# Encoder trunk on 8 cores: state space setup beside the first FFN, scan over 128 blocks of 16

**Profiler page.** How to read it: one execution, slowest core, us unless ns; L and a number is a source line. 1 busy time by engine, 2 the same in 40 slices (tenths; PEclk the granted TensorE clock), 3 DMA queues, 4 the chain that set the end, 5 groups by cost and what they waited for, 6 DMA issues and landing times.

```text
span 4421.1 us, 54569 instructions; the slowest of 8 cores (4390.2 to 4421.1 us)
## 1 busy us (share of the span) xinstructions
PE 3288.1 (74%) x18487; PEld 1642.2 (37%) x18777; DVE 1939.2 (44%) x3022; ACT 1356.0 (31%) x2877; POOL 519.9 (12%) x486
## 2 busy tenths in 40 slices
PE   7999990112000647699999787888879999899998
PEld 3444440112000213244446464645434444344444
DVE  5523344886777024233343343433453334443333
ACT  4211131004554013111145657565641112321111
POOL 0000000000000021000004444344420000000000
PEclk9999995555555568899999898989989999999999
DMA  4511203001000530522002222212132220142101
GB/s 120 84 21 18 36 1 63 15 29 53 0 0 4 139 67 1 86 36 36 10 10 28 31 26 30 30 21 34 20 63 43 36 36 24 21 85 36 34 4 77
DMA packets 188991, 166.84 MB, mean 38 GB/s; under 512 B 77042, under 2 KB 163250, under 8 KB 187700
## 3 DMA queue, kind: packets, MB, share of 16 engines
q0 software_dynamic: 115632, 103.82, 15.5%
q1 hardware_dynamic: 63876, 55.33, 4.3%
q10 hardware_dynamic: 9216, 4.20, 0.4%
HBM read 238.82 MB, written 23.07 MB: 59 GB/s over the span
## 4 chain that ended last, share of the span: by engine, by line
PE 63%; DVE 16%; issue 7%; ACT 6%; DMA 4%; POOL 2%; SPq 1%; DVEq 1%; ACTq 1%; POOLq 0%
PE ps L490 27%; PE ps L503 12%; PE ps L961 5%; PE ps L974 4%; PE ps L573 3%; DVE s_T L1830 3%; DVE s_Z L1837 2%; DVE s_T L1833 2%; PE ps L1533 1%; PE ps L1029 1%; PE ps L652 1%; PE ps L632 1%; POOL at_P L1250 1%; PE ps L936 1%; PE ps L361 1%
## 5 line engine op out<-in xcount | busy, mean ns | idle before, releaser
L490 PE MATMUL ps<-hT,ffn_wgu 128*128 128x512 bf16 x5520 | 1228.5, 381 | 61.5 <-DMA ffn_wd<-ffn_w_down 40.6
L490 PEld LDWEIGHTS ps<-hT,ffn_wgu 128*128 128x128 bf16 x5632 | 552.1, 98 | 728.3 <-issue 71.0
L515 ACT ACTIVATE ffn_sg<-ps 128x512 f32<-128x512 f32 x352 | 209.4, 597 | 1425.4 <-PE ps L490 1406.3
L534 DVE TENSOR_TENSOR ffn_act<-ffn_sg,ps 128x512 bf16<-128x512 f32 x352 | 241.1, 688 | 913.7 <-PE ps L490 895.7
L503 PE MATMUL ps<-ffn_act,ffn_wd 128*128 128x512 bf16 x2759 | 619.1, 379 | 5.2 <-DVE ffn_act L534 0.5
L543 DVE TENSOR_TENSOR xT<-xT,ps 128x512 f32<-128x512 f32 x512 | 346.5, 687 | 233.6 <-PE ps L503 233.0
L503 PEld LDWEIGHTS ps<-ffn_act,ffn_wd 128*128 128x128 bf16 x2816 | 271.6, 98 | 342.7 <-issue 23.3
L1530 PE MATMUL ps<-s_Uy,s_Tst 128*128 128x256 bf16 x64 | 25.3, 395 | 430.3 <-DMA s_Uy<-s_dh 430.3
L1250 POOL TENSOR_TENSOR at_P<-at_P,at_EB 128x512 bf16<-128x512 bf16 x256 | 292.7, 1165 | 279.7 <-ACT at_P L1171 279.0
L1582 ACT CAST s_Hist<-s_Z 128x64 bf16<-128x64 f32 x512 | 194.1, 540 | 190.1 <-DVE s_Z L1837 190.1
L1265 DVE TENSOR_TENSOR at_acc<-at_acc,ps 128x512 f32<-128x512 f32 (+2 forms) x160 | 137.0, 893 | 198.5 <-PE ps L1029 198.3
(11 more groups left out here) (201 smaller groups left out, 3559.8 us busy)
## 6 DMA issues: line engine op xcount, KB each, us to landing
ffn_wgu<-ffn_w_gate_up POOLq DMA_DIRECT2D x16, 1536.0 KB, 17.4
ffn_wgu<-ffn_w_gate_up POOLq DMA_DIRECT2D x16, 1280.0 KB, 14.6
ffn_wd<-ffn_w_down POOLq DMA_DIRECT2D x8, 1536.0 KB, 29.7
ffn_wd<-ffn_w_down POOLq DMA_DIRECT2D x8, 1280.0 KB, 21.5
xin<-x SPq DMA_DIRECT2D x16, 512.0 KB, 6.2
out<-xo SPq DMA_DIRECT2D x16, 512.0 KB, 2.7
at_wq<-attn_w_qkv POOLq DMA_DIRECT2D x24, 256.0 KB, 4.4
at_wk<-attn_w_qkv POOLq DMA_DIRECT2D x24, 256.0 KB, 4.7
```

The source lines that it names most:

```text
L490: ins = e.matmul(ps[:], wgu[:, c, half, cols(fi * 128, 128)], self.hT[:, c, cols(tb * TB, TB)], start=c == 0, stop=c == KC - 1)
L515: e.activation(self.sg[i % 2][:], k.of(("gate", n, gi, tb, fi))[:], AF.Silu).then_inc(k.sig("silu").tick(k.freed(("gate", n, gi, tb, fi), ...
L534: e.tensor_tensor(a[:, fi, :], self.sg[i % 2][:], k.of(("up", n, gi, tb, fi))[:], ALU.mult).then_inc(k.sig("gated").tick(k.freed(("up", n, ...
```

**Starting point.**

| what | value |
|---|---|
| time, median of 2 runs | 4483.01 us (4420.38 and 4545.63) |
| the profiled execution's own time | 4422.51 us |
| its span, slowest core | 4421.1 us (cores 4390.2 to 4421.1) |
| busy PE / DVE / ACT / POOL | 74% / 44% / 31% / 12% |
| mean granted TensorE clock, both dies | 0.861 and 0.862 |
| granted clock, 670 to 1000 us | 0.50 to 0.53 |
| granted clock, 330 to 640 us | 0.98 |

**Reference program.**

```python
def swiglu(h, w_gate_up, w_down):
    gate, up = jnp.split(h @ w_gate_up, 2, axis=-1)          # 1024 -> 2 x 2816
    return (jax.nn.silu(gate) * up) @ w_down                 # 2816 -> 1024

def _s5_direction(u, lam_re, lam_im, log_dt, b_re, b_im, c_re, c_im, reverse):
    # 64 groups of 16 channels, 64 complex states per group
    lam = lax.complex(lam_re, lam_im)
    dt = jnp.exp(log_dt)[:, None]
    lam_bar = jnp.exp(lam * dt)
    b_bar = ((lam_bar - 1.0) / lam)[..., None] * lax.complex(b_re, b_im)
    bu = einsum('bsgp,gnp->bsgn', u, b_bar)
    h_t = lam_bar * h_(t-1) + bu_t                           # associative scan, forward or reverse
    return jnp.einsum('gpn,bsgn->bsgp', c, hs).real

def s5_mixer(h, ...):
    y = y_fwd + y_bwd + d_skip * h
    g = jax.nn.gelu(y)
    val, gate = jnp.split(g @ w_glu, 2, axis=-1)
    return val * jax.nn.sigmoid(gate)
```

**Patch.**

- The matrices of S5 are no longer made in the S5 phase but beside FFN 0, eight chunks of four groups per half (`S5Setup`), hooked in behind each (group, position block) of the FFN, called a slot; the FFN now has six groups (4, 4, 4, 4, 4, 2), so 24 slots. GpSimd makes the angles, the discretised B and W; VectorE makes V; TensorE transposes W and computes the impulse response K of each group; ScalarE does sines, exponentials and copies. W, V and K go to DRAM, and T is made from K by overlapping DRAM to DRAM transfers, with no mask or add.
- Blocks have 16 positions: 128 scan steps in place of 256. A block's 256 inputs are two halves of 128 rows, so W, V and T take two matmul parts each, at 128 columns.
- Parameters come laid out for this by the host (`s5_lam`, `s5_ldt`, `s5_bc`).
- The input u goes from the normed tile to its blocked form within SBUF (64 transfers), and is not read again from DRAM. y still goes through DRAM, chunk by chunk.
- The four pieces of the GLU weights are all loaded after the last output matmul.

The core of the diff (blank lines and parts of functions left out; in `S5Setup` the removed lines of the old code that stand between are left out too):

```diff
+FGROUPS4 = [(0, 4), (4, 4), (8, 4), (12, 4), (16, 4), (20, 2)]
...
     def pool(self, e, w):
+        for gi in range(2):
+            self.weights(e, w, gi)
+        if self.side:
+            self.side.pool_begin(e, w)
+            for c in range(8):
+                self.side.pool_chunk(e, w, c, 0)
+                if c % 2:
+                    self.weights(e, w, 2 + c // 2)
+                self.side.pool_chunk(e, w, c, 1)
+            return
+        for gi in range(2, self.last + 1):
...
                     ins.then_inc(k.sig("down").tick((n, gi, tb, dc)), 1)
+                if self.side:
+                    self.side.pe_slot(e, w, gi * NTB + tb)
...
+class S5Setup:
...
     def sp(self, e, w):
...
+        k, dr = self.k, self.k.dr
+        w.wait_ge(k.sig("freq"), ("fnet0", "all"))
+        for to, name in ((self.LAM, "s5_lam"), (self.LDT, "s5_ldt"), (self.EX, "c_s5expo")):
+            e.dma_start(out=to[:], in_=dr[name]).then_inc(k.sig("su_consts").tick("all", by=16), 16)
+        for c in range(2):
+            self.load(e, w, c)
+        for c in range(8):
+            for d in range(2):
+                w.wait_ge(k.sig("su_dve"), ("V", c, d))
+                e.dma_start(out=k.s5_vd.ap()[c, d], in_=self.V[d][:].rearrange("p r g q -> p (r g q)")).then_inc(
+                    k.sig("su_Vd%d" % d).tick(c, by=16), 16)
+            for d in range(2):
+                w.wait_ge(k.sig("su_Wev"), (c, d))
+                e.dma_start(out=k.s5_wd.ap()[c, d], in_=self.Wst[:].rearrange("p r b g n -> p (r b g n)")).then_inc(
+                    k.sig("su_Wd").tick((c, d), by=16), 16)
+            for gh in range(2):
+                w.wait_ge(k.sig("su_Kev"), (c, gh))
+                for gi in range(4):
+                    e.dma_start(out=k.s5_kd.ap()[gh, c, gi], in_=self.Kst[gh][cols(32 * gi, 16), :]).then_inc(
+                        k.sig("su_Kd%d" % gh).tick(c, by=16), 16)
+            if c + 2 < 8:
+                self.load(e, w, c + 2)
+            if c:
+                self.toeplitz(e, w, c - 1)
+        self.toeplitz(e, w, 7)
+    def load(self, e, w, c):
+        k = self.k
+        if c >= 2:
+            w.wait_ge(k.sig("su_dve"), ("V", c - 2, 1))
+            w.wait_ge(k.sig("su_pool"), ("C", c - 2))
+        e.dma_start(out=self.BC[c % 2][:], in_=k.dr["s5_bc"][c]).then_inc(k.sig("su_BC%d" % (c % 2)).tick(c, by=16), 16)
+    def toeplitz(self, e, w, c):
+        k = self.k
         for gh in range(2):
+            w.wait_ge(k.sig("su_Kd%d" % gh), c)
+        for j in range(8):
+            for gh in range(2):
+                e.dma_start(out=k.s5_td.ap()[c, cols(16 * j, 16), gh], in_=k.s5_kd.ap()[gh, c, :, :, cols((7 - j) * 16, 384)].rearrange(
+                    "g p q -> p g q")).then_inc(k.sig("su_Td").tick(c, by=16), 16)
...
+    def angles(self, e, w, sh, rdt, idt, ex, ar, xs, xc, label):
+        tt, ch = e.tensor_tensor, self.ch
+        n = sh[1] * sh[2] * sh[3]
+        ai, kk = [t[:, 0:n].rearrange("p (d g x) -> p d g x", d=sh[1], g=sh[2]) for t in self.pt]
+        ch.wait_ge()
+        tt(ar[:], rdt.unsqueeze(3).to_broadcast(sh), ex, ALU.mult).then_inc(ch.tick(), 1)
+        tt(ai, idt.unsqueeze(3).to_broadcast(sh), ex, ALU.mult).then_inc(ch.tick(), 1)
+        for x, shift in ((xs, 0.0), (xc, math.pi / 2.0)):
+            ch.wait_ge()
+            e.tensor_scalar(kk, ai, shift, 1.0 / TWO_PI, ALU.add, ALU.mult).then_inc(ch.tick(), 1)
+            ch.wait_ge()
+            e.tensor_scalar(kk, kk, MAGIC, None, ALU.add).then_inc(ch.tick(), 1)
+            ch.wait_ge()
+            e.tensor_scalar(kk, kk, MAGIC, -TWO_PI, ALU.subtract, ALU.mult).then_inc(ch.tick(), 1)
+            ch.wait_ge()
...
+    def pool_chunk(self, e, w, c, part):
+        k, ch, tt = self.k, self.ch, e.tensor_tensor
+        cre, cim, BC = self.CRE[c % 2], self.CIM[c % 2], self.BC[c % 2]
+        if part == 0:
+            w.wait_ge(k.sig("su_act"), ("powers", c))
+            ch.wait_ge()
...
+                w.wait_ge(k.sig("su_K"), (c - 1, 1))
...
+            ch.wait_ge()
+            e.tensor_copy(self.Bb[:], self.Bx[:]).then_inc(ch.tick(), 1)
+            e.tensor_copy(self.Cb[:, :, 0], BC[:, 1, :, 0]).then_inc(ch.tick(), 1)
+            e.tensor_scalar(self.Cb[:, :, 1], BC[:, 1, :, 1], -1.0, None, ALU.mult).then_inc(ch.tick(("C", c)), 1)
+            if c < 7:
+                self.prepare(e, w, c + 1)
+        d = part
+        if c:
+            w.wait_ge(k.sig("su_W"), (c - 1, d))
+        else:
+            w.wait_ge(k.sig("sumsq"), ("ffn0", NTB - 1))
+        self.outer(e, ch, self.W[d], d, 0, c, self.Bx[:, d], self.pt, False, ("W", c, d))
...
+    def outer(self, e, ch, out, d, slot, c, X, ts, neg_im, label):
+        tt = e.tensor_tensor
+        q4 = [128, 2, 16, 16]
+        t1, t2 = [t[:].rearrange("p (g a b) -> p g a b", g=2, a=16) for t in ts]
+        for g in (0, 2):
...
+            ch.wait_ge()
+            tt(t1, cr, xr, ALU.mult).then_inc(ch.tick(), 1)
+            tt(t2, ci, xi, ALU.mult).then_inc(ch.tick(), 1)
+            ch.wait_ge()
+            tt(o_r, t1, t2, ALU.subtract).then_inc(ch.tick(), 1)
+            ch.wait_ge()
+            tt(t1, cr, xi, ALU.mult).then_inc(ch.tick(), 1)
+            tt(t2, ci, xr, ALU.mult).then_inc(ch.tick(), 1)
+            ch.wait_ge()
+            if neg_im:
+                e.scalar_tensor_tensor(o_i, t1, -1.0, t2, ALU.mult, ALU.subtract).then_inc(ch.tick(label), 1)
+            else:
+                tt(o_i, t1, t2, ALU.add).then_inc(ch.tick(label), 1)
...
+            c = s // 2
+            w.wait_ge(k.sig("su_pool"), ("angles", c))
+            if c >= 2:
+                w.wait_ge(k.sig("su_pool"), ("W", c - 2, 1))
+                w.wait_ge(k.sig("su_dve"), ("V", c - 2, 1))
+            e.activation(self.CIM[c % 2][:], self.XS[:], AF.Sin).then_inc(k.sig("su_act").tick(("powers", c)), 1)
+            e.activation(self.CRE[c % 2][:], self.XC[:], AF.Sin).then_inc(k.sig("su_act").tick(("powers", c)), 1)
+            e.activation(self.AR[:], self.AR[:], AF.Exp).then_inc(k.sig("su_act").tick(("powers", c)), 1)
         for d in range(2):
...
+    def pe_slot(self, e, w, s):
+        k = self.k
         for d in range(2):
+            if s >= 2 + d and (s - 2 - d) % 2 == 0 and s - 2 - d < 16:
+                c = (s - 2 - d) // 2
+                for ri in range(2):
+                    t = ("W", c, d, ri)
                     ps = k.bk.take(t)
                     w.wait_ge(*k.freer(t))
+                    w.wait_ge(k.sig("su_pool"), ("W", c, d))
+                    pv = ps[:].bitcast(BF16)
+                    for b in range(2):
+                        for g in range(4):
+                            ins = e.transpose(pv[:, cols((b * 4 + g) * 128, 128)], self.W[d][:, ri, g, cols(b * 128, 128)], k.identb[:])
+                    ins.then_inc(k.sig("su_W").tick((c, d, ri), (c, d)), 1)
+        if s >= 3 and s % 2 == 1 and s < 19:
+            c = (s - 3) // 2
             for d in range(2):
+                w.wait_ge(k.sig("su_dve"), ("V", c, d))
+            w.wait_ge(k.sig("su_pool"), ("C", c))
             for gh in range(2):
...
+    def dve_slot(self, e, w, s):
+        k = self.k
+        if s == 0:
+            self.cd = Chain(w, k.sig("su_dve"), "su")
+            w.wait_ge(k.sig("su_act"), "small")
+            self.factors(e, w)
+        c, d = divmod(s - 1, 2)
+        if 0 <= c < 8:
+            w.wait_ge(k.sig("su_pool"), ("powers", c))
+            w.wait_ge(k.sig("su_BC%d" % (c % 2)), c)
+            if s == 1:
+                w.wait_ge(k.sig("normed"), ("ffn0", NTB - 1))
+            if c:
+                w.wait_ge(k.sig("su_K"), (c - 1, 1))
+                w.wait_ge(k.sig("su_Vd%d" % d), c - 1)
+            self.outer(e, self.cd, self.V[d], d, 1, c, self.BC[c % 2][:, 1, d], self.dt, True, ("V", c, d))
...
+class S5(Phase):
...
+    def to_U(self, e, w, odd):
+        k = self.k
+        w.wait_ge(k.sig("normed"), ("s5", NTB - 1))
+        for j in range(odd, 8, 2):
+            for g8 in range(8):
+                e.dma_start(out=self.U[cols(16 * j, 16), g8:64:8, :],
+                            in_=self.hTp[cols(16 * g8, 16), :, j, :]).then_inc(
+                    k.sig("s5_U%d" % odd).tick("all", by=16), 16)
...
+    def sp(self, e, w):
+        k, dr = self.k, self.k.dr
+        w.wait_ge(k.sig("down"), (self.prev.name, len(self.prev.groups) - 2, NTB - 1, KC - 1))
+        for i in (0, 1, 2, 3, 12, 13):
+            self.load_W(e, w, i)
+        self.to_U(e, w, 0)
+        for i in (4, 5, 6, 7, 8, 9, 10, 11, 14, 15):
+            self.load_W(e, w, i)
+        e.dma_start(out=self.dsb[:], in_=dr["d_col"]).then_inc(k.sig("s5_d8").tick("all", by=16), 16)
+        for c in range(8):
+            w.wait_ge(k.sig("s5_y_act"), c)
+            w.wait_ge(k.sig("s5_y_dve"), c)
+            e.dma_start(out=k.s5_yd.ap()[c].rearrange("g a c -> a g c"), in_=self.Yst[c % 2][:]).then_inc(
```

(213 more changed lines are left out.)

629 lines of the change are left out of this document (224 added, 405 removed), and 4 rows, old and new, of the table PARAM_SPECS.

**Outcome.** Faster: a run takes 5.5% less time than it did.

| | before | changed |
|---|---|---|
| time of the slowest core, typical run | 4424 us | 4178.8 us |
| ratio to before, 95% interval | | 0.945 (0.943 to 0.946) |
| span of core 4 in the profiled execution | 4392.2 us | 4158.0 us |
| granted TensorE clock of core 4, scan | 0.50 | 0.50 |

What follows compares the result with a forecast made beforehand. VectorE setup, scan and transfers, not TensorE, were taken to bound the FFN-to-GLU stretch. A gain of about 518 us less 176 us back in FFN 0 nets about 340: 4421 - 340 = 4080 us, range 3990 to 4190.

Steps and rivals of the forecast that it cites:

- the 960 us from FFN 0 to the GLU: From FFN 0's last matmuls at 655 us to the GLU's first at 1615: VectorE setup, scan and transfers, TensorE not the limit.
- 128 steps of the same shapes: Scan: 256 steps at 1.5 us each become 128, taking about 192 us.
- 176 us were foreseen: FFN 0: growth over eight chunks, each about 60 us in place of 38, with TensorE waiting in order for W.
- half of W's 34 us: GpSimd beside FFN 0: W takes 24 operations of 512 elements per chunk, 1.43 us each, 34 us in all.
- 15 us of small operations: GpSimd beside FFN 0: some 25 small operations per chunk besides W, about 15 us.
- The 704: Output matmuls, mostly 128 columns wide: 115 us with weight loads, from 0.26 us for 256 columns.
- the new stretch: FFN 0's last matmuls to the GLU: 50 + 50 + 192 + 115 + 35 = 442 us, a gain of about 518 us.
- the last y, the skip and the weights: Between output matmuls and GLU: last y, skip and GLU weights take 35 us.
- the norm with moving u: Ahead of the input matmuls: only the norm and moving u stay, about 50 us.
- that overpriced term: Input matmuls: 512 of half the columns, about 50 us with evictions.
- The feared chunk of 120 us: FFN 0: GpSimd, TensorE and 29 transfers run in turn; FFN 0 grows 650 us, total 4555; slower by over 2%: 0.01.

**Why the prediction was right, and where it was wrong.**

**Main cause.** The kernel is faster by 5.5% (4424 to 4179 us) because 312 us of setup left the path between norm and input matmuls, and 214 us left between the scan's start and the output matmuls (190 of scan, the rest a wait for a re-read input); about 290 us came back. With the scan alone cut from 256 to 128 steps the kernel before took 4237 to 4247 us and its GLU began 189.8 us earlier: counted so, most of the net gain is the scan. The setup was not free beside the FFN: FFN 0 grew by 207 us. The output matmuls grew by 63 us, because most of them write every second PSUM column: with neighbouring columns the stage took 96 us, instead of 164 and of 101 before.

**The direction, and why.** The prediction read that TensorE did not limit the 960 us from FFN 0 to the GLU. That was right, and the forecast of a clear gain rests on it: norm to input matmuls fell from 342.5 to 30.3 us on the compared core.

**The scan: right.** 128 steps of the same shapes were put at 192 us, and 191.3 us were measured from scan to output matmuls. Keeping u in SBUF also removed the re-read that 25 us of waiting belonged to; with the scan alone halved that wait stayed.

**FFN 0: the mechanism right, the size too small.** The setup was foreseen in eight chunks, each held up because GpSimd starts W (the map from input to block state) only after TensorE has made K (the impulse response) of the chunk before. 176 us were foreseen, from chunks of 60 us instead of 38; 207 came, from chunks of about 68. The step that failed is the price of GpSimd's chain behind K. By the prediction's own terms (half of W's 34 us, and 15 us of small operations) it is about 32 us, and 39.6 us were measured: new B 7, angles 14, half of W 18. So the price of W was nearly right, and the small operations took 21 us instead of 15. Eight waits for W cost TensorE 115.8 us. With the angles moved ahead of GpSimd's wait for K they cost 44.6 us and the kernel took 4104 us, 75 less, so this order is what most of the waiting was. Chunks of 68 us would make 240 us by the prediction's way of counting (eight times 68 less 38); 207 came, as only six of the eight waits were of 18 us, so that counting erred to the other side.

The kernel before with its FFN in six groups and nothing beside it cost 25 us more, which the prediction did not have as a term. About 43 us are TensorE's own transposes and K (about 3.0 + 2.4 us in each of eight chunks). The rest of the 207, some 23 us, was not tried by a run, but the traces show where it lies: the FFN's own matmuls (2111 in the trace after, 2112 before) were busy for 489.1 us instead of 465.3. The granted clock was 0.87 from 263 to 750 us on the compared core, and 0.99 to 1.00 in the FFN before up to 650 us, which fits; that TensorE's waits brought the clock down is not shown.

**The output matmuls: the failed step.** The 704 were put at 115 us, by scaling 0.26 us for 256 columns to half the width. The stage took 164.2 us: eight matmuls of 128 columns took 1.82 us, 0.228 each, against 0.24 for 256 columns before, so halving the width saved nearly nothing. With the same matmuls writing neighbouring PSUM columns the eight took 0.96 us, the stage 96 us and the kernel 4102 us. The scaling by columns was sound; that these matmuls, which write every second PSUM column, take about twice the time was missing. The Trainium skill, in "TensorE: Matmul & The Clock Gate", section "Back-to-back issue gap", gives the gap of an isolated matmul of N columns as about N / 1.2 ns at the low clock; 107 ns for 128 columns is an estimate by it. The trace comes near it with neighbouring columns (0.96 / 8 = 0.120 us) and is at about twice that with every second one (0.228).

**After the GLU's start: a term left out.** 22 us were lost there on the compared core, and 2 to 27 on the undisturbed four, 14 in the mean. The GLU's matmuls span 167.5 us instead of 159.9 (7 to 8 us more on each of the four); the chain of waits shows the next norm's scaling on VectorE, two and six operations long, now between the skip operations of later blocks. This was read from the two traces and not tried, and the cause of the rest is open.

**The sum.** 4080 us was named and 4179 came, inside the range of 3990 to 4190. The gain was overrated by about 100 us; on the compared core, where the stretch that the prediction read at 960 us was 950, 45 lie in the new stretch (487 us from the FFN's last matmul to the GLU, instead of 442), 31 in FFN 0 and 22 after the GLU's start. The 45 are themselves a sum with a piece of luck in it: the output matmuls took 49 us more than foreseen, the last y, the skip and the weights 11 more (46 instead of 35) and the norm with moving u 9 more (59 instead of 50), while the input matmuls, put at 50 us, took 27. Without that overpriced term the forecast would have been 23 us further off. The feared chunk of 120 us, with all engines one after the other, did not come: a chunk took 68.

**What to carry to other kernels.**

Work put beside a busy phase is priced by its longest dependent chain per step first, and not by the sum of each engine: list what the in-order engine must do between the signal it waits for and the one it gives, and move all that needs neither to the time in which it idles. Once it hardly idles, its sum is the next limit. When a block is split into interleaved halves, let the matmuls write neighbouring PSUM columns and put the interleaving into the copy out of PSUM. That last step, with the right order of y kept, was not run here.

**What the runs showed of the hardware.**

- A matmul of 128 columns into every second PSUM column took 0.228 us at a granted clock of 0.50, and 0.120 us into neighbouring columns; 256 neighbouring ones took 0.24 us. Reading every second column of the moving operand cost nothing of this: L1796 and L1797 kept it, and fell from 0.21 to 0.11 us.
- GpSimd and VectorE slowed down beside each other when VectorE worked on operands in SBUF. Core 4 of the changed kernel, in order of time (start, us), all on 128x512 f32 operands:

```profile
240.53 0.68 DVE L1495 TENSOR_TENSOR su_dt<-su_CIM,su_BC 128x512 f32<-128x512 f32 x1
...
255.12 1.06 POOL L1490 TENSOR_TENSOR su_pt<-su_CIM,su_Bx 128x512 f32<-128x512 f32 x1
255.29 0.69 DVE L571 TENSOR_TENSOR xT<-xT,ps 128x512 f32<-128x512 f32 x1 [0.17 <-PE ps L525]
...
263.35 1.50 POOL L1490 TENSOR_TENSOR su_pt<-su_CIM,su_Bx 128x512 f32<-128x512 f32 x1
263.86 1.54 DVE L1495 TENSOR_TENSOR su_dt<-su_CIM,su_BC 128x512 f32<-128x512 f32 x1
```

  The same GpSimd line took 1.06 us while VectorE did a residual add with one input in PSUM (`ps`), and 1.50 while it made V from two inputs in SBUF; that residual add took 0.69 us and lost nothing. So it was all through the setup: of GpSimd's 128 products of this shape for W, the 55 that ran beside none of VectorE's V operations took 1.05 to 1.10 us, and the 59 wholly beside them had a median of 1.50. VectorE's products for V had a median of 0.89 us beside GpSimd's smaller operations, and 1.44 beside those of 512 elements. The Trainium skill, "GPSIMD Engine Reference", section "Engine selection", calls GpSimd about twice slower than VectorE on operations with two inputs. The fastest of each here stand at 1.5 to one (1.05 and 0.68 us), and side by side GpSimd is no longer the slower. That one causes the other's slowness is read from which operations overlap; no run took either away.
- Part of the 21 us of GpSimd's small operations is this too: an operation of 128 elements per partition (L1462) took 0.40 us at its fastest and 0.85 in the median, and in the chunk shown above it took 0.85 us beside VectorE's V, which the same signal (K) had released. Even 0.40 us for 128 elements is more than a quarter of the 1.05 us for 512. In the changed kernel, core 4:

```profile
L1462 POOL TENSOR_TENSOR su_pt<-su_FIM,su_BC x16: 402/847/850, 227.2 to 699.7; 128x128 f32<-128x128 f32 x16
```
